# Encoder block on eight cores: eight gate blocks held in SBUF in place of three, four spilled in place of nine

## The diff under test

Four of the nine early blocks stay spilled (10, 11, 13, 15) and come first; the blocks 1, 3, 5, 7, 9 join 0, 2, 4 as held ones. The ten new halves lie from the address 114880 up, where scan tables and then the output weights `wo4` to `wo8` lie; they are written once the last scan product is done, and `wo4` to `wo7` are loaded one by one in the merge, each after the held block under it has been used. `wo0` and `wo1` move from D to behind the first late gate weights. In ScalarE's turns the step M1 (its part of the load of the last mixer tile `gT`) moves ahead of one gate step. The number of matmuls, tanh instructions and merge instructions is unchanged.

```diff
-EARLY = (1, 3, 5, 7, 9, 10, 11, 13, 15)
-HELD = (0, 2, 4)
+EARLY = (10, 11, 13, 15)
+HELD = (0, 2, 4, 1, 3, 5, 7, 9)
 LATE = (6, 8, 12, 14)
@@ tiles
-        self.hold = [t("hold%d" % i, [128, 512], F32, 65728 + 2048 * i if i < 4 else 207040 + 2048 * (i - 4)) for i in range(6)]
+        self.hold = [t("hold%d" % i, [128, 512], F32, 2048 * i + (65728 if i < 4 else 207040 - 8192 if i < 6 else 114880 - 12288)) for i in range(16)]
@@ act_d
                     e.wait_ge(k.sig("vP").sem, k.sig("vP").of("M1", 7, 1))
+                if h >= 6:
+                    e.wait_ge(k.sig("pS").sem, k.sig("pS").of("out", 7, 1))
@@ pool_m
     for kq in range(4):
-        e.wait_ge(k.sig("aD").sem, k.sig("aD").of("gate", EARLY[kq + 2], 0))
+        e.wait_ge(k.sig("aD").sem, k.sig("aD").of("gate", (EARLY + HELD)[kq + 2], 0))
         e.dma_start(out=flat(k.wgl[:, 2 * kq:2 * kq + 2, :]), ...)
         yield
-    e.wait_ge(k.sig("aD").sem, k.sig("aD").of("gate", EARLY[-3], 1))
-    wo(0)
-    yield
-    e.wait_ge(k.sig("aD").sem, k.sig("aD").of("gate", EARLY[-2], 1))
-    wo(1)
-    yield
-    e.wait_ge(k.sig("pD").sem, k.sig("pD").of("gate", 4, 1))
+    e.wait_ge(k.sig("pD").sem, k.sig("pD").of("gate", HELD[-1], 1))
     ws(0)
     ws(1)
@@
-    for q in range(4, 8):
+    for q in range(2):
         wo(q)
         yield
     for m in range(5, 16):
@@
+        if m in (7, 10, 11, 13):
+            q = 4 + (7, 10, 11, 13).index(m)
+            e.wait_ge(vM.sem, vM.of("up", 2 * q - 7, 1))
+            wo(q)
         ws(m)
@@ TURNS: act
-        "... S3 U1 S4 U1 S9 U4 S1 U1 S1 U3 M1 U10 M24 W16 ..."
+        "... S3 U1 S4 U1 S9 U4 S1 U1 S1 U2 M1 U11 M24 W16 ..."
@@ TURNS: pool, sp
-        "E6 W8 D63 M1 D1 M1 D1 M1 D1 M1 D2 M30 O104 "
+        "E6 W8 D63 M1 D1 M1 D1 M1 D1 M1 D2 M26 O104 "
-        "N25 S17 D7 ... S1 D3 M1 D1 M5 D1 M1 D1 M5 D9 M1 D4 M36 F18 O11 "
+        "N25 S17 D7 ... S1 D3 M1 D1 M5 D1 M1 D1 M5 D3 M32 F18 O11 "
```

More of the change, by code:

```diff
@@ L2146 @@
     "pool":
-        "E6 W8 D63 M1 D1 M1 D1 M1 D1 M1 D2 M30 O104 ",
+        "E6 W8 D63 M1 D1 M1 D1 M1 D1 M1 D2 M26 O104 ",
     "sp":
-        "N25 S17 D7 S4 D8 S4 D3 S2 D3 S1 D10 S1 D3 M1 D1 M5 D1 M1 D1 M5 D9 M1 D4 M36 F18 O11 ",
+        "N25 S17 D7 S4 D8 S4 D3 S2 D3 S1 D10 S1 D3 M1 D1 M5 D1 M1 D1 M5 D3 M32 F18 O11 ",
 }
```

## The computation

```python
h = rms_norm(h_stream, g_mix_pre[l])
proj = h @ w_in[l]                                     # (B, L, 8192)
u_s, x_c, b_c, c_c, gl_s, gl_c = jnp.split(proj, splits, axis=-1)
y_s = s5_bidirectional(u_s, ...)                       # the scan, "S"
y_s = jax.nn.gelu(y_s)
y_s = y_s * jax.nn.sigmoid(y_s @ w_glu[l] + b_glu[l])
y_s = y_s @ w_s_up[l]                                  # (B, L, 2048)
v = centred_dwconv3(c_c * x_c, conv_w[l], conv_b[l])
y_c = (b_c * v) @ w_c_up[l]
merged = jax.nn.sigmoid(gl_s + gb_s) * y_s + jax.nn.sigmoid(gl_c + gb_c) * y_c
h_stream = h_stream + rms_norm(merged @ w_o[l], g_mix_post[l])
# then the SwiGLU FFN, hidden width 5632, with its own norms
```

## Where the time went without the edit

| what | value |
|---|---|
| median of 3 runs | 1866.63 us (1806.34 to 1916.17) |
| the profiled execution | 1804.64 us, its slowest core's span 1803.5 us |
| spans of the eight cores | 1795.7 to 1803.5 us |
| TensorE busy | 1744.5 us, 97% |
| VectorE, ScalarE, GpSimd busy | 39%, 29%, 7% |
| HBM read, written | 302.29 MB, 36.24 MB |

### One profiled run, no edit

The page is one execution under the profiler, slowest core; times in us unless marked ns, Lnnn a source line. Parts: engine busy times, 40 slices in busy tenths (PEclk is TensorE's granted clock), DMA queues, the critical chain, the costliest instruction groups (busy, mean ns, idle before and its releaser), DMA issues.

```text
span 1803.5 us, 26665 instructions; the slowest of 8 cores (1795.7 to 1803.5 us)
## 1 busy us (share of the span) xinstructions
PE 1744.5 (97%) x9871; PEld 869.8 (48%) x10024; DVE 697.5 (39%) x870; ACT 515.4 (29%) x971; POOL 120.1 (7%) x262
## 2 busy tenths in 40 slices
PE   5999999999999899999999999999999999999998
PEld 3686555544444344444544444444444444444443
DVE  4577898898887114417510101010101010101023
ACT  5774666565655120015400000000000000101010
POOL 1000000000000011000000000000000000000000
PEclk9999999999999999999999999999999999999999
DMA  9637444456757869856944445464554422434457
GB/s 235 195 115 148 79 86 84 72 120 125 149 111 148 200 114 228 218 127 192 255 80 71 81 83 103 71 115 84 100 102 84 80 36 68 90 65 80 81 150 226
DMA packets 90541, 218.65 MB, mean 121 GB/s; under 512 B 34672, under 2 KB 35312, under 8 KB 86160
## 3 DMA queue, kind: packets, MB, share of 16 engines
q0 software_dynamic: 31744, 121.71, 39.5%
q1 hardware_dynamic: 55504, 90.07, 16.7%
q10 hardware_dynamic: 3168, 5.15, 0.8%
HBM read 302.29 MB, written 36.24 MB: 188 GB/s over the span
## 4 chain that ended last, share of the span: by engine, by line
PE 88%; DMA 3%; issue 3%; SPq 2%; ACT 2%; DVE 1%; POOL 0%; ACTq 0%; DVEq 0%; POOLq 0%
PE ps L1592 34%; PE ps L1129 19%; PE ps L1599 17%; PE ps L1424 5%; PE ps L541 3%; PE ps L1325 3%; PE ps L535 2%; SPq L1823 2%; PE ps L1319 2%; DMA wus<-w_in 1%; PE ps L1291 1%; PE ps L941 1%; DMA xin<-xseq 1%; DMA gs_d<-keep 0%; PE ps L850 0%
## 5 line engine op out<-in xcount | busy, mean ns | idle before, releaser
L1592 PE MATMUL ps<-hN,wf 128*128 128x512 bf16 x2759 | 605.1, 379 | 3.0
L1592 PEld LDWEIGHTS ps<-hN,wf 128*128 128x128 bf16 x2816 | 275.4, 98 | 331.8
L1129 PE MATMUL ps<-hT,wr 128*128 128x512 bf16 (+1 forms) x1887 | 379.9, 354 | 10.5 <-ACT keep L1191 7.2
L1599 PE MATMUL ps<-wfo,agr 128*128 128x512 bf16 x1380 | 302.6, 379 | 1.5
L1129 PEld LDWEIGHTS ps<-hT,wr 128*128 128x128 bf16 x1920 | 181.6, 98 | 180.9 <-issue 14.8
L1675 DVE TENSOR_TENSOR agr<-ps,sgt 128x512 bf16<-128x512 f32 x88 | 60.8, 691 | 536.7 <-PE ps L1592 536.7
L1599 PEld LDWEIGHTS ps<-wfo,agr 128*128 128x128 bf16 x1408 | 137.8, 98 | 166.1
L1642 ACT ACTIVATE sgt<-ps 128x512 f32<-128x512 f32 x88 | 52.3, 597 | 536.2 <-PE ps L1592 536.1
L1424 PE MATMUL ps<-wo,mgd 128*128 128x512 bf16 x500 | 111.0, 379 | 1.3 <-DVE mgd L1393 0.6
L1684 DVE TENSOR_TENSOR facc<-ps,gp2a 128x512 f32<-128x512 f32 x24 | 16.6, 692 | 212.2 <-ACT sqj L1651 212.2
L1651 ACT ACTIVATE sqj<-ps 128x512 bf16<-128x512 f32 x32 | 19.1, 597 | 267.9 <-PE ps L1599 267.9
(11 more groups left out here) (213 smaller groups left out, 1364.2 us busy)
## 6 DMA issues: line engine op xcount, KB each, us to landing
wf<-w_ffn_in POOLq DMA_DIRECT2D x88, 512.0 KB, 5.1
wr<-w_in POOLq DMA_DIRECT2D x52, 512.0 KB, 6.3
wfo<-w_ffn_out POOLq DMA_DIRECT2D x16, 1408.0 KB, 9.8
xb<-xT SPq DMA_DIRECT2D x16, 512.0 KB, 4.7
yc_d<-keep SPq DMA_DIRECT2D x32, 256.0 KB, 3.3
yr<-yc_d SPq DMA_DIRECT2D x32, 256.0 KB, 9.6
wo<-w_o POOLq DMA_DIRECT2D x16, 512.0 KB, 14.1
xr<-xseq SPq DMA_DIRECT2D x16, 512.0 KB, 8.7
```

Of the source, the lines that this page charges most:

```text
L1129: ins = e.matmul(d_bank(k, name)[:, 0:hi - lo], lhsT=w[:, q, :], rhs=src[:, q, lo:hi], start=q == 0, stop=q == nk - 1)
L1592: ins = e.matmul(k.ps[n % 6][:], lhsT=w[:, q, :], rhs=k.hN[:, q, 512 * blk:512 * blk + 512], start=q == 0, stop=q == 15)
L1599: ins = e.matmul(k.ps[t][:], lhsT=k.agr[:, 11 * kc + q, 128 * t:128 * t + 128], rhs=k.wfo[kc][:, q, :], start=kc == 0 and q == 0, stop=kc ...
```

## On the chip

Change in run time: -0.36%.

Over 20 executions each the changed kernel takes 1801.72 us (median), the kernel before 1807.81 us. The ratio is 0.9964 with a 95% interval of 0.995 to 0.9978: 0.36% or 6.5 us faster, a small gain but clear of the noise, and "same" by the 2% rule. The ratio leaves the disturbed executions of both kernels out; they are what made the first median of before so high. The profiled execution after took 1802.62 us; its slowest core is core 2 (span 1801.5 us), and core 6, the one that the rows of before show, has 1798.3 us against 1803.5.

The account below looks back on a forecast made before the run. TensorE, busy 97% of the span, was taken to bound the kernel. Idle time of 3.97 us plus 1.8 us of slow matmuls gave 5.8 us, from the profiled 1804.64 us to 1799 us; range 1790 to 1862 us.

Parts of the forecast that it names:

- the first stop: Gate blocks, eighth half's tanh, still spilled after the change: TensorE's idle time of 3.19 us ending at 598.41 stays.
- the second goes: Gate blocks, from the ninth half on: held tiles wait for no store, so TensorE's idle time of 3.97 us goes.
- slow matmuls behind it: Behind the 3.97 us idle time, 12 matmuls took 4.44 us against 2.6 us undisturbed: 1.8 us more to gain.
- the relief is worth nothing: Merge: 2.5 MB less gate stores and as much less reloads gain no time, TensorE being busy 19.95 of 20 us.
- nothing there either: Merge: four blocks of output weights move in, wanted only after the projection's first quarter, and cost no time.
- The feared way to a slower kernel: Gate stage: ScalarE's earlier last mixer tile load waits over 14 us, TensorE's banks run out; priced 12 us, 1811 us.

## Review

### Why the prediction was right in its sum, and wrong on the merge

**The main cause, forecast and shown.** The kernel before stopped TensorE in its gate blocks, twice on core 6 and two to five times on the others, because a tanh could not write its spill buffer until an older store had landed. The prediction said that the first stop stays, since the eighth half is still spilled, that the second goes, since from the ninth half on the results are held, and that this gives 3.97 us of idle time plus 1.8 us of slow matmuls behind it, 5.8 us. Measured: 6.5 us over the whole kernel (ratio 0.9964, interval 0.995 to 0.9978, which is 4.0 to 9.0 us). With only four such waits put back into the changed kernel, everything else as changed, the ratio was 0.9997: the gain hangs on them. TensorE's idle time for these tanh instructions, in the mean of the cores, was 6.5 us before, 3.8 after, 6.8 with the waits back.

**How much of the number is luck.** On core 6, from which the forecast was read, its terms came true. The stop of 3.97 us is gone. The last 216 gate matmuls ahead of the GLU, which take 46.8 us in the kernel where no stop is left (the one with a store issued ahead), took 50.3 us before and 48.6 us after, so 1.7 us of slow running went. The first stop also shrank by 0.6 us (3.19 to 2.58), the stage began 0.4 us later, and the first GLU matmul came 5.94 us earlier. But the eight cores together gained less in the profiled executions: 2.8 us of idle time and 1.4 us of slow running in the mean, a GLU start 3.5 us earlier, and on core 0 one that was over 5 us later. The slowest core's span fell by only 2.0 us there, 1803.5 to 1801.5. The measured time is that of whichever core is slowest in each execution, so the nearness of 5.8, read from one core of one execution, to 6.5 us is in part luck.

**Which stop stays.** The prediction said that the first stop stays at 3.19 us, because the tanh of the eighth half waits for a store that sits behind forty small loads in SyncE's queue. The stop does stay, but it lasts 1.8 to 7.6 us by core. With that store issued ahead of the loads the stop vanished on all eight cores and the ratio became 0.9926. The forty loads kept SyncE from 569.82 to 594.86 us in the kernel before, 0.63 us each, while the tanh that waited for the store behind them began 3.5 us after that store was issued. The Trainium skill, page "DMA: Bandwidth & Descriptors", section "Issuing engines are not separate DMA queues", says that spreading DMAs over issuing engines saves only the sequencer's time, which is usually small against the DMA itself. For one load the trace agrees, 0.63 us of issuing against a median of 4.3 us to landing; forty of them in a row held the store back by 25 us.

**Slow matmuls behind a stop.** The 1.8 us were read from one row and are a size of that execution, not a constant. With the waits back, 32 matmuls behind a stop took 9.9 us and not 6.8 on the slowest core, 3 us more. In the changed kernel four cores stopped for 1.8 to 2.1 us and lost nothing behind the stop (the 208 matmuls took 45.05 us, 0.2166 us each), core 6 stopped for 2.58 us and lost 1.7 us, and on core 0, behind 7.51 us, 12 matmuls took 5.28 us and started 0.43 us apart, twice as long: the lower of the clock's two levels, 1.2 and not 2.4 GHz. The length of the stop does not settle it alone: in the kernel before, 12 matmuls behind a stop of 2.08 us on core 0 took 4.2 us and not 2.6. The granted clock at 600 to 620 us was 0.85 with two stops (3.19 and 3.97 us, before), 0.94 with one (2.58 us, after), 0.69 on the slowest core with the waits put back (3.41 and 3.62 us), and 1.00 with none. The Trainium skill, page "TensorE: Matmul & The Clock Gate", section "What's actually happening", describes this as a gate between 1.2 and 2.4 GHz that follows how busy the array has been; the traces agree in that the clock of these windows falls only where TensorE had stopped.

**The step that failed: "the relief is worth nothing" and the weights' move gives "nothing there either".** Together they came to zero, 113.6 us of merge before and 113.5 after, but the second is wrong by itself and the first does not hold beside the moved weights. The prediction argued that TensorE was 19.95 of 20 us busy in the merge although the DMA was full, so that less traffic brings nothing, and that four blocks of weights more, wanted late, harm nothing. But the merge had only some slack left: VectorE already waited 22.4 us there for `yr`, the reloads of the convolution branch, without TensorE feeling it. With the weight loads moved and nine blocks still reloaded, that wait grew to 42.9 us on the slowest core, TensorE waited 8.1 us for VectorE, the merge took 118.1 to 123.8 us by core in place of 113.6, and the kernel was slower, 1.0048. Blocks held but stored and reloaded as often as before gave the same long merge, and 1.0025. Only with five reloads fewer do the moved weights fit: 113.5 us, with VectorE waiting 20.4 to 35.1 us. So the holding pays twice, once with a visible gain in the gate stage and once by paying for the weight loads that its own tiles push into the merge. That the 2.6 MB less of stores did nothing for the gate stage was right: with them put back, and no tanh waiting for them, the one idle time stayed at 3.9 us and the ratio was 0.9951 (0.9908 to 0.9993). The part without moved weights and with few reloads was not tried, since the held tiles lie where those weights are loaded; whether the merge would be shorter than 113.5 us there stays open, but TensorE's idle time in it is under 3 us.

**The feared way to a slower kernel** was ScalarE's load of the last mixer tile, now one tanh earlier: if it had to wait more than 14 us for its store, TensorE's banks would run out. On core 6 ScalarE issued the store at 602.48 and the loads at 612.80 us, 10.3 us later, with no stop of TensorE, and no core stopped a second time for a gate tanh. It did not happen.

### What to carry to other kernels

A buffer that waits for a store waits for the queue that issues the store: look where the store stands in that queue before making more room. A stretch with TensorE at 99% and the DMA full can still have slack, and what the second engine waits for its loads gives a hint of it; here the longest single wait told more than the total. In the kernels whose merge stayed at 113.5 to 114.9 us, VectorE's total wait for `yr` was up to 38.9 us and its longest wait at most 5.9 us; where the merge took 116 us and more, the total began at 34.7 us and the longest wait was 6.5 us or more on every core. When a change takes loads out and puts others in, price each alone, since their sum can be zero by luck. And when a change keeps work from waiting, count which instance of the wait it reaches first, here the ninth of twenty-four halves and not the eighth, and read the wait on every core: the stop that stayed was 1.8 us on one core and 7.6 us on another.

### What the hardware showed that was not expected

The small loads (32 KB each) held SyncE 0.63 us each in the kernel before (core 6) and 0.60 to 0.77 us in the changed one by core (23.9 us for forty on core 6, 30.8 us on core 0), and the length of the one stop that is left goes with it: 2.6 us on core 6, 7.5 us on core 0. With the store issued ahead of them, 48 such loads took 44.5 us on the slowest core, 0.93 us each. What makes issuing one take longer stays open. The full DMA share alone said nothing about whether TensorE would stop: it was 1.04 in an undisturbed part of the merge before, and 1.02 in a part of it that lost 2.7 us of TensorE's time, when stores and reloads were kept (core 0, 720 to 740 us).
